# A transformer block on eight cores: own units beside the first block of keys, or only from the second on

## The edit

```diff
-OWN_BESIDE = (3, 4, 4, 4, 4, 4, 4, 4)
-FIRST_BESIDE = (0, 0, 0, 0, 0, 1, 1, 1)
+OWN_BESIDE = (4,) * KV_UNITS
+FIRST_BESIDE = (0,) * KV_UNITS
```

## The program it belongs to

```python
h = rms_norm(x, norm_mix)
proj = h @ w_in             # q, k, v of 8 differential heads, q, k, v of 8 forgetting heads, forget logits
# two attentions over all earlier tokens (block-causal with ALiBi; causal with cumulative log forget gates)
gates = sigmoid(h @ w_gate + b_gate)
merged = g_diff * (oa @ w_branch_diff) + g_fox * (ob @ w_branch_fox)
x = x + merged @ w_out
u = relu(rms_norm(x, norm_mlp) @ w_mlp_up)
return x + (u * u) @ w_mlp_down
```

## Baseline

| | us |
|---|---|
| median of three runs | 943.46 |
| the three runs | 941.75, 943.46, 956.96 |
| the profiled execution | 940.92 |
| its span, first to last instruction of the slowest core (core 3) | 939.1 |
| spans of the eight cores | 927.2 to 939.1 |
| TensorE busy on core 3 | 787.3 |

### One profiled run, no edit

The page is one execution under the profiler, slowest core; times in us unless marked ns, Lnnn a source line. Parts: engine busy times, 40 slices in busy tenths (PEclk is TensorE's granted clock), DMA queues, the critical chain, the costliest instruction groups (busy, mean ns, idle before and its releaser), DMA issues.

```text
span 939.1 us, 8779 instructions; the slowest of 8 cores (927.2 to 939.1 us)
## 1 busy us (share of the span) xinstructions
PE 787.3 (84%) x3650; PEld 370.6 (39%) x3650; DVE 139.7 (15%) x267; ACT 149.0 (16%) x238; POOL 60.2 (6%) x125
## 2 busy tenths in 40 slices
PE   5888999999998999999999986667767766676666
PEld 4665555666654557777663321111111111111111
DVE  3332122342243330200001010000000000000000
ACT  3343123232331532212110000000000000000000
POOL 0001411230122013000000000000000000000000
PEclk9989999999999999999999999999999999999999
DMA  8977667586768695298999999999999999999996
GB/s 273 274 241 238 229 224 239 195 253 226 258 230 261 241 312 205 91 286 301 318 318 339 327 336 333 327 339 335 329 336 333 333 333 334 327 339 331 328 334 234
DMA packets 73960, 268.53 MB, mean 286 GB/s; under 512 B 8512, under 2 KB 8640, under 8 KB 73792
## 3 DMA queue, kind: packets, MB, share of 16 engines
q1 hardware_dynamic: 73920, 267.97, 86.5%
HBM read 267.41 MB, written 0.52 MB: 285 GB/s over the span
## 4 chain that ended last, share of the span: by engine, by line
PE 48%; DMA 47%; DVE 2%; ACT 1%; issue 0%; SPq 0%; ACTq 0%; DVEq 0%
DMA raw_more<-in_stream 32%; DMA raw<-in_stream 12%; PE own_bank L1029 11%; PE kv_bank L994 5%; PE kv_bank L995 5%; PE kv_bank L1000 5%; PE kv_bank L1049 4%; PE kv_bank L1029 4%; PE kv_bank L1063 3%; PE kv_bank L1050 3%; PE kv_bank L1051 3%; DMA raw<-in_x_tiles 3%; PE scratch L1078 1%; PE scratch L1134 1%; PE scratch L1156 1%; PE scratch L1102 1%
## 5 line engine op out<-in xcount | busy, mean ns | idle before, releaser
L994 PE MATMUL kv_bank<-hi,h_hi 128*128 128x512 f32 x256 | 109.5, 428 | 16.9 <-DVE h_lo L709 15.1
L1029 PE MATMUL own_bank<-raw,own_st 128*64 128x512 f32 x440 | 107.8, 611 | 17.4 <-DMA raw<-in_stream 13.1
L995 PE MATMUL kv_bank<-hi,h_lo 128*128 128x512 f32 x256 | 104.3, 407 | 0.0
L1029 PE MATMUL kv_bank<-raw_more,own_st 128*64 128x512 f32 x204 | 55.0, 617 | 26.2 <-DMA raw_more<-in_stream 26.1
L1029 PE MATMUL own_bank<-raw_more,u_st 128*64 128x512 f32 x204 | 55.0, 617 | 25.5 <-DMA raw_more<-in_stream 25.2
L1029 PE MATMUL kv_bank<-raw_more,u_st 128*64 128x512 f32 x208 | 56.1, 618 | 23.2 <-DMA raw_more<-in_stream 22.9
L1029 PE MATMUL own_bank<-raw_more,own_st 128*64 128x512 f32 x200 | 52.6, 614 | 18.3 <-DMA raw_more<-in_stream 18.1
L994 PEld LDWEIGHTS kv_bank<-hi,h_hi 128*128 128x128 f32 x256 | 50.8, 199 | 36.6 <-ACT hi L511 15.5
L1000 PE MATMUL kv_bank<-lo,h_hi 128*128 128x512 f32 x256 | 63.3, 389 | 0.0
L1029 PEld LDWEIGHTS own_bank<-raw,own_st 128*64 128x64 f32 x440 | 27.0, 136 | 81.6 <-issue 44.9
L719 DVE TENSOR_TENSOR lo<-raw,hi 128x1024 fp32r<-128x1024 f32 x32 | 39.2, 1226 | 130.3 <-ACT hi L511 130.2
(11 more groups left out here) (206 smaller groups left out, 721.3 us busy)
## 6 DMA issues: line engine op xcount, KB each, us to landing
raw_more<-in_stream SPq DMA_DIRECT2D x270, 512.0 KB, 18.8
raw<-in_stream SPq DMA_DIRECT2D x210, 512.0 KB, 8.6
raw<-in_x_tiles SPq DMA_DIRECT2D x8, 512.0 KB, 13.5
raw<-in_x_rows SPq DMA_DIRECT2D x8, 512.0 KB, 9.5
raw<-in_x_chunks SPq DMA_DIRECT2D x8, 512.0 KB, 8.5
gates<-in_b_gate SPq DMA_DIRECT2D x2, 512.0 KB, 19.8
const<-in_consts SPq DMA_DIRECT2D x1, 961.0 KB, 13.9
x<-in_own_rows SPq DMA_DIRECT2D x1, 512.0 KB, 10.4
```

What stands on the lines that cost most here:

```text
L994: nc.tensor.matmul(kv_bank[t][:, :], h_hi[:, k, rows], high, start=(k == 0), stop=False)
L995: nc.tensor.matmul(kv_bank[t][:, :], h_lo[:, k, rows], high, start=False, stop=False)
L1029: done = nc.tensor.matmul(bank[rows, :], st[:, u], r[:, N * a:N * (a + 1)], start=(u == 0), stop=(u == units - 1))
```

## Timing with the edit

Run time went down by 1.1%.

| | before | after |
|---|---|---|
| median of four runs, us | 943.25 | 932.11 |
| ratio, with its 95% interval | | 0.9885 (0.9862 to 0.9907) |
| profiled execution, us | 940.92 | 932.04 |
| span of the slowest core, us | 939.1 (core 3) | 930.3 (core 5) |

Any kernel has executions that are some per cent slower, whatever its code, and one such run on each side (956.96 us before, 947.73 after) is left out of the ratio.

What follows compares the result with a forecast made beforehand. The prediction took TensorE to bound the stage from 350 to 400 us and loads the tail; 4.20 + 4.1 - 1.75 = 6.5 us off 942.0 gave 935.5 us, range 929 to 942.

Steps and rivals of the forecast that it cites:

- Which stage passes a gain on: Load-bound tail runs at one rate; a microsecond won before about 350 us comes back whole at that core's end.
- Three own units leave block 0, +4.20 on core 3, ends 2.31 and 8.72: Key block 0: unit 1.0 starts 6.89 us sooner, less 2.69 for own units done later; net +4.20 us on core 3.
- The block ends, +4.1: Ends of 16-own-unit blocks: bank copies hide behind the next key unit, so four q_tok and gates waits go, +4.1 us.
- The clock at the first block's end, -1.75: Unit 1.0 after 2.88 us idle: part runs at the low clock, costing 1.75 us, ends 0 and 3.2.
- What else moves, 0: Work after a block (q_norm, gates' sigmoid) and reordered loads: later q_norm stays covered by TensorE's work, cost 0.
- the rival of another load: Unit 1.0 waits for a row tile instead, the block 0 term vanishes, 2.3 us gain left, 939.7 us; chance 0.17.
- The turn of q: VectorE's other work delays q's chain, TensorE stands 1.6 us at each of two turns, 938.7 us; chance 0.06.
- the slow splits of block 3: Key block 3: VectorE's slow row-tile splits fall on more tiles and TensorE waits, 947.9 us; chance 0.04.
- the rival in which the clock holds: End of block 0: no clock loss after the idle piece, gain 8.3 us, 933.7 us; chance 0.20.

Runs made afterwards that it cites:

- e5: Changed kernel with key block 0 still empty of own units, but the four block ends back where the kernel before had them; ratio 0.9943 to the kernel before.
- e3: Changed kernel with a single own unit put back behind unit 0.5, taken from behind unit 1.0; ratio 0.9963 to the kernel before.
- e4: Changed kernel with three own units put behind unit 0.7, the last of block 0, and one left behind unit 1.0; ratio 0.9864 to the kernel before.
- e1: Changed kernel with block 0 still empty, but three own units behind unit 1.0 and five behind 3.0, so blocks end mid-step; ratio 1.0033 to the kernel before.

## Looking back

### Why the prediction came out, step by step

*Which stage passes a gain on.* Right. The tail runs at one rate whenever it starts: 607.2 us from unit 3.7 to the end on both sides.

*Three own units leave block 0, +4.20 on core 3, ends 2.31 and 8.72.* The mechanism was right and e5 and e3 show it; the size was taken from the one core that ended last in one execution. On the mean of the cores block 0 is worth 4.4 to 4.8 us with the clock's loss in it, where the forecast had 4.20 - 1.75 = 2.45. The wait for the first own load differs from core to core and between executions (2.5 to 7.7 us in the two profiles of before), and once it is gone another core ends last. The mean of the eight would have been the better term: the same arithmetic on all cores of the trace of before gives 5.9 us. Core 3 itself did not come out as said. Unit 1.0 began there at 62.3 us, not near 68, as unit 0.5 began 2.6 us sooner than before and took 5.6 us in place of 8.6. That was luck: up to there both kernels run the same steps, and on the mean of the cores unit 0.5 began at 43.1 and 42.4 us in the first two profiles and at 43.0 and 43.2 in the second two.

*The block ends, +4.1.* Mis-sized: 5.6 to 6.0 us. The forecast counted idle time only. What is beyond the waits is that runs of own units are broken, and the steps show it, as from unit 1.3 on their lengths on the median core agree within 0.02 us between the two profiles of a kernel. With a block's end in it a step took 1.42 us longer than after the change for q (key units 1.3 and 1.7) and 1.08 for gates (2.3 and 2.7), so 0.2 us each beyond the waits of 1.20 and 0.85. And the turn of q, which stood inside a run as well, cost 0.31 and 0.35 us (1.5 and 2.1); here is the second on core 3 before, against the rows of the turn after the change above:

```profile
182.07 2.80 PE L1029 MATMUL own_bank<-raw,own_st 128*64 128x512 f32 x12
184.80 0.66 PE L1078 MATMUL scratch<-const,q_tok 128*128 128x128 f32 x4
185.38 1.08 PE L1029 MATMUL own_bank<-raw,own_st 128*64 128x512 f32 x4
```

Together these are 2 x 1.42 + 2 x 1.08 + 0.66 = 5.7 us.

*The clock at the first block's end, -1.75.* The idle piece came as said, 2.82 us. The loss came on five of eight cores in each of two profiles, 1.3 to 2.9 us, on the mean 1.3 and 1.1 us. The same idle piece of 2.82 us left the clock at 1.00 on core 3 and at 0.86 on core 5. The Trainium skill (TensorE: Matmul & The Clock Gate, Part 1: The HAM clock gate) says that the moment at which the clock rises varies from run to run. Here two cores of one execution differ in whether it fell at all.

*What else moves, 0.* Right for q_norm, with 6.3 us to spare (I had counted 1.4 with the whole chain). Wrong for the loads: with four own units behind unit 1.0 the own loads of step 1.1 come late, which makes the stretch 0.7 and 1.3 us longer than in e4 on the mean of the cores in the two profiles. That is a small form of the rival of another load.

*The rivals.* The turn of q and the slow splits of block 3 did not show: 72.0 us and 72.4 from 3.1 to 3.7, and one slow group of splits at most, 1256 ns as in the earlier trace rows:

```profile
L727 DVE SCALAR_TENSOR_TENSOR h_lo<-raw,x_stat,h_hi x32: 477/481/1256, 260.7 to 338.4; 128x256 fp32r<-128x256 f32 x32
```

The measured 932.1 us lies nearest to the rival in which the clock holds (933.7), but not for that reason: it held on three cores of eight only, and the two savings were larger than the forecast had them. So of the 10.4 us that a core gains on the mean, about 4.6 are block 0's and 5.8 the ends'; 2.45 and 4.1 were forecast.

### What to carry to other kernels

A small load-fed unit put early "to fill" a stage can be the one that waits: look at what stands ahead of its load in the queue, and try it behind the last unit, where an engine idles anyway. Where two blocks share a bank, put the end of a block behind other work, or at least not right behind the instruction that the copying engine follows; a wait of two microseconds there cost up to 1.7 us more by the clock, on about half of the occasions. When cores run free and the slowest counts, size a term by all cores, not by the one that happened to be last.

### What the runs showed of the hardware that was not expected

TensorE fell to the low clock after idle pieces of about 2 us, but not each time, and more often the longer they were: at the end of block 0 on 7 of 28 occasions after 1.81 us and on 28 of 40 after 2.8 us, at the block ends of e1 on 17 of 32 after 2.06 or 2.12 us, where three own units then took up to 4.49 us in place of 2.8. The same cores held the clock at one end and lost it at another. And the transfers' rate in the tail was 331 to 334 GB/s on every core in the first two profiles and 326 to 332 in the second two, whether a core was 12 us ahead of the others or behind.
